# Both k pieces multiplied with x before it is normed, v and q behind them, and warm-up products ahead

## The diff under test

1. The weights of k 0 are issued ahead of x, the parameters by ScalarE's queue, the constants behind the sixth piece.
2. x_hl is first made from x times the norm weight alone, tile by tile as x lands, and both k pieces are multiplied with it. The sums of squares (three engines share the squares and their pair sums, in eight buffers of their own) are multiplied on TensorE between the tiles of k 0.
3. Meanwhile x is normed as before, and x_hl is written a second time, each tile once k 1 has used it. v 0 and q 0 take turns tile by tile on this one. The drained k is multiplied by the token's factor on VectorE.
4. 20 products of ones, 128x128, go into a spare bank ahead of everything.
5. A piece goes to the home with the fewest earlier pieces among those open at the start. The schedule and the shifts of stages are other ones (the first lines and a few of the later ones are shown); x 15, the last full piece, now stands ahead of all of gb. Stage cb waits for one more semaphore.

```diff
@@ -62,6 +62,7 @@
 RAW = 12
 RING = 2
 LEAD = 3
+WARM = 20
 LANE = 32
 POS = P // LANE
 GROUPS = 3
@@ -113,99 +114,99 @@
 
 SCHEDULE = """
 k 0 0:
-q 0 0-3: k_drain 0, dt_parts, k_norm 0, q_drain
-k 1 0: k_drain 1
-v 0 0: k_norm 1, q_norm, v_drain 0
-C 0 0: v_turn 0, q_turn 0, q_turn 1, q_turn 2, conv_taps B 0, v_drain 1
-v 1 0: conv_drain B 0, v_turn 1
-B 0 0: att_score 0, att_score 1
-x 0 0: page_turn 0 0, att_turn 0, att_score 2, att_score 3, conv_drain x 0, conv_silu B 0, att_turn 1, att_pv 0, conv_taps x 0
-x 1 0: att_pv 1
-C 0 1: conv_drain x 1, att_turn 2, att_score 4, conv_taps x 1, att_score 5, att_turn 3, conv_silu x 0, page_turn 1 0, conv_taps x 2, att_pv 2
-x 2 0: conv_drain x 2, att_turn 4, att_score 6, att_score 7, page_turn 0 1, att_turn 5
-C 0 2: att_pv 3, C_drain, conv_silu x 1
-C 0 3: page_turn 1 1
...
+k 1 0:
+v 0 0:
+q 0 0-3: k_square 0, k_square 1, k_norm 0, dt_parts, q_drain, k_norm 1, v_drain 0, q_norm
+v 1 0: v_turn 0, q_turn 0, v_drain 1, q_turn 1, q_turn 2, conv_drain B 0
+B 0 0: conv_taps B 0, conv_silu B 0, v_turn 1, att_score 0, conv_taps x 0, att_score 1
+x 0 0:
+C 0 0: att_score 2, att_turn 0
+C 0 1: page_turn 0 0, conv_drain x 0, att_turn 1, att_pv 0, att_score 3
+x 1 0: att_pv 1, conv_drain x 1, conv_silu x 0, att_turn 2, att_score 4, att_turn 3, att_pv 2, att_score 5
+x 2 0: conv_drain x 2, conv_taps x 1, att_turn 4, att_score 6
+C 0 2:
+C 0 3: att_score 7, att_pv 3, att_turn 5, conv_taps x 2, page_turn 1 0
+x 3 0: page_turn 0 1, page_turn 1 1, att_turn 6, att_pv 4, att_pv 5, conv_drain x 3, c_turn, s_score 0, conv_silu x 2, att_turn 7, C_drain, conv_taps x 3, s_score 1, conv_silu x 1, valid_load, c_taps
+B 1 0: conv_silu x 3, s_weigh, s_score_new, c_silu, att_pv 6
...
-x 15 0: conv_taps x 15, b_turn 3, new_states 2
-pa 0 2: gb_drain, y_norm 0, y_square 3, new_states 3, y_norm 1
-pb 0 3: y_scale 2
-pb 0 6-7 01: y_scale 3
-pb 0 6-7 2: m_turn 0, pb_drain, m_turn 1, m_turn 2
-out 0 2-3 2: out_drain, h2_turn 0, h2_turn 1, h2_turn 2
...
+x 15 0: b_turn 3, y_square 1, conv_taps x 15, y_new 2
+gb 0 0:
+pa 0 2: y_norm 0, y_square 3, y_norm 1, y_scale 0, gb_drain, new_states 3
+pb 0 6-7 01:
+pb 0 6-7 2: m_turn 0, m_turn 1, m_turn 2
+out 0 2-3 2: h2_turn 0, h2_turn 1, y_scale 3, h2_turn 2, y_scale 2, out_drain, x1_root, pb_drain
...
@@ -278,7 +279,7 @@
     return max(here - LEAD, before)
 
 
-SPLITS = [[f for f in range(1, len(FULL_PIECES)) if split_step(f) == s] for s in range(len(STEPS))]
+SPLITS = [[f for f in range(3, len(FULL_PIECES)) if split_step(f) == s] for s in range(len(STEPS))]
 
 
 def stage_step(*stage):
@@ -290,15 +291,15 @@
 
 
 LATER = {
...
 }
 
 
@@ -449,6 +450,8 @@
         q_rows = after_flat[:, 0:GROUPS * CHUNK].rearrange("p (g c) -> p g c", g=GROUPS)
         early.close()
 
+        x_even = [sq[:, 0, 0:WIN], sq[:, 1, 0:WIN], after[:, 0, :], after[:, 1, :]]
+        x_odd = [keep[:, 0, :], keep[:, 1, :], conv_acc[:, 0, 0:WIN], conv_acc[:, 1, 0:WIN]]
         wt = gate_room[:, 0, :].rearrange("p (a t) -> p a t", a=2)
         wt_new = gate_room[0:NS, 1, 0:P]
         v_new = gate_room[0:NS, 1, D // 2:D // 2 + NKV * HD]
@@ -609,7 +612,7 @@
         home_holds = [[] for _ in homes]
         home_of = []
         for p in range(NP):
-            h = min(range(len(homes)), key=lambda h: (home_free[h], h))
+            h = min(range(len(homes)), key=lambda h: (max(home_free[h], 0), len(home_holds[h]), h))
             home_of.append((h, len(home_holds[h])))
             home_holds[h].append(p)
             home_free[h] = split_step(FULL_PIECES.index(p)) if PIECES[p][0] in FULL else LAST_USE[p]
@@ -686,16 +689,19 @@
 
         @block.sync
         def _(sp):
-            for i in range(4):
+            def load_x(i):
                 sp.dma_start(x_in[:, 2 * i:2 * i + 2, :], x_t[:, 2 * i:2 * i + 2, :]).then_inc(sem(f"x_in{i}"), 16)
-            sp.dma_start(par[:, :], params).then_inc(sem("par_in"), 16)
+
             for p in range(NP):
                 wait_home(sp, p)
                 sp.dma_start(weight(p), weights[p]).then_inc(sem(f"home_in{home_of[p][0]}"), 16)
                 if p == 0:
+                    for i in range(KD // 2):
+                        load_x(i)
+                elif p == 5:
                     sp.dma_start(const[:, :], consts).then_inc(sem("const_in"), 16)
                     sp.dma_start(wdt[:, :, :], w_dt).then_inc(sem("wdt_in"), 16)
-                elif p == 4:
+                elif p == 8:
                     sp.dma_start(conv_old[:, :, :], conv_state).then_inc(sem("conv_old_in"), 16)
                     sp.dma_start(dt_par[:, 0:2], dt_params).then_inc(sem("dt_par_in"), 16)
             store_rows(sp, 0)
@@ -712,6 +718,9 @@
             pool.memset(conv_src[:, :, 0:HALO], 0.0).then_inc(sem("conv_zeros"), 1)
             pool.memset(x_own_t[:, :, C_M:LANES], 0.0)
             pool.memset(att[:, :, MINE:LANES], 0.0).then_inc(sem("own_padded"), 1)
+            for i in range(KD // 2):
+                pool.wait_ge(sem(f"x_in{i}"), 16)
+                pool.tensor_tensor(x_odd[i], x_in[:, 2 * i + 1, :], x_in[:, 2 * i + 1, :], ALU.mult).then_inc(sem("x_odd_squared"), 1)
             in_page = PAGE // STEP
             pool.dma_start(page_no[:, 0:1], pages[0].unsqueeze(1).to_broadcast([PAGES, in_page])).then_inc(sem("pages_in"), 16)
             pool.dma_start(row_no[:, 0:1], row_in_page[0:in_page, 0].unsqueeze(0).to_broadcast([PAGES, in_page])).then_inc(sem("pages_in"), 16)
@@ -755,7 +764,7 @@
                     if n >= KD:
                         pool.wait_ge(sem("y_begun"), n // PG - 1)
                     elif n < KD // 2:
-                        pool.wait_ge(sem("x_split"), KD)
+                        pool.wait_ge(sem("x_split"), 2 * KD)
                         x_in_free(pool)
                     else:
                         for a in range(2):
@@ -840,14 +849,17 @@
         @block.tensor
         def _(pe):
             pe.wait_ge(sem("cols_made"), 1)
-            for i in range(KD // 2):
-                pe.wait_ge(sem("x_squared"), i + 1)
+            for _ in range(WARM):
+                pe.matmul(W[3][:, 0:P], ones, ones)
+
+            def x_squares(i):
+
+                pe.wait_ge(sem("x_pair_squared"), i + 1)
                 for h in range(2):
-                    mm = pe.matmul(spare(("x_ss", h))[:, 0:HALF], ones, conv_acc[:, i % 2, h * HALF:(h + 1) * HALF], start=i == 0, stop=i == KD // 2 - 1)
+                    cols = slice(h * HALF, (h + 1) * HALF)
+                    mm = pe.matmul(spare(("x_ss", h))[:, 0:HALF], ones, x_odd[i][:, cols], start=i == 0, stop=i == KD // 2 - 1)
                     if i == KD // 2 - 1:
                         mm.then_inc(is_full(("x_ss", h)), 1)
-                if i < KD // 2 - 1:
-                    mm.then_inc(sem("x_summed"), 1)
 
             def full_product(outs, w, k, start, stop):
 
@@ -932,21 +944,35 @@
                     pe.wait_ge(sem("lo_made"), f + 1)
                 if f == 0:
                     pe.wait_ge(sem("x_split"), k + 1)
+                elif f == 2:
+                    pe.wait_ge(sem("x_split"), KD + k + 1)
                 w = [half[:, f % RING, k * P:(k + 1) * P] for half in (w_hi, w_lo)]
                 mm = full_product([bank(u, h)[:, 0:HALF] for h in range(2)], w, k, k == 0, k == KD - 1)
                 if k == KD - 1:
                     mm.then_inc(sem("step_done"), 1)
+                elif f == 1:
+                    mm.then_inc(sem("x_raw_used"), 1)
 
             def full_step(s):
 
                 for k in range(KD):
                     full_tile(s, k)
 
-            def first_steps():
+            def raw_steps():
 
                 for k in range(KD):
                     full_tile(0, k)
-                    own_tile(1, k // PAIR, k % PAIR)
+                    if k % 2:
+                        x_squares(k // 2)
+                full_step(1)
+
+            def normed_steps():
+
+                full_tile(2, 0)
+                for k in range(KD):
+                    if k + 1 < KD:
+                        full_tile(2, k + 1)
+                    own_tile(3, k // PAIR, k % PAIR)
 
             def turn_lanes(out, rows):
 
@@ -1254,10 +1280,12 @@
                         y_old=y_old, y_new=y_new, new_states=new_states, y_norm=y_norm, h2_turn=h2_turn, x1_root=x1_root, open_mixer=open_mixer)
             for s, step in enumerate(STEPS):
                 if s == 0:
-                    first_steps()
-                elif step.what in FULL:
+                    raw_steps()
+                elif s == 2:
+                    normed_steps()
+                elif s > 3 and step.what in FULL:
                     full_step(s)
-                elif s > 1:
+                elif s > 3:
                     own_step(s)
                 for name, *a in stages(s, "pe"):
                     if name in work:
@@ -1288,14 +1316,29 @@
                     wait_step(act, FIRST_USE[FULL_PIECES[f - RING]])
```

(163 more changed lines are left out.)

## The program it belongs to

```python
def hybrid_layer(x, k_past, v_past, conv_state, ssm_state, p):
    h = rmsnorm(x, p['norm1_w'])
    proj = h @ p['w_in']
    q, k, v, z, xbc, dt, ga, gb = jnp.split(proj, _split_points(IN_SIZES), axis=-1)
    q = rmsnorm(q.reshape(b, T, N_Q_HEADS, HEAD_DIM), p['q_norm_w']).reshape(...)
    k = rmsnorm(k.reshape(b, T, N_KV_HEADS, HEAD_DIM), p['k_norm_w'])
    ...
    attn = stick_breaking_attention(q, k_all, v_all, sb_bias, past)
    xbc, conv_new = causal_conv(xbc, conv_state, p['conv_w'], p['conv_b'])
    xs, Bm, Cm = jnp.split(jax.nn.silu(xbc), ...)
    y, ssm_new = ssd_chunked(xs, dt, A, Bm, Cm, ssm_state)
    y = (y + d_skip * xs) * jax.nn.silu(z)
    y = rmsnorm(y, p['ssd_norm_w'])
    merged = jax.nn.sigmoid(ga) * (attn @ p['w_pa']) + jax.nn.sigmoid(gb) * (y @ p['w_pb'])
    x = x + merged @ p['w_out']
    h2 = rmsnorm(x, p['norm2_w'])
    return x + (jax.nn.silu(h2 @ p['w_gate']) * (h2 @ p['w_up'])) @ p['w_down'], ...
```

## Where the time went without the edit

| what | value |
|---|---|
| time, median of 3 runs | 480.37 us (475.95 to 537.02) |
| the profiled execution, its own time | 481.07 us |
| its span (slowest core) | 479.3 us |
| TensorE matmuls, busy | 443.7 us (93%) |
| TensorE weight loads, busy | 330.2 us (69%) |
| VectorE busy | 216.7 us (45%) |
| ScalarE busy | 136.0 us (28%) |
| GpSimd busy | 85.1 us (18%) |
| bytes moved by the DMA engines | 96.85 MB, mean 202 GB/s |

### Profiler output for the unedited kernel

How to read it: one execution, slowest core, us unless ns; L and a number is a source line. 1 busy time by engine, 2 the same in 40 slices (tenths; PEclk the granted TensorE clock), 3 DMA queues, 4 the chain that set the end, 5 groups by cost and what they waited for, 6 DMA issues and landing times.

```text
span 479.3 us, 12695 instructions; the slowest of 8 cores (470.1 to 479.3 us)
## 1 busy us (share of the span) xinstructions
PE 443.7 (93%) x5511; PEld 330.2 (69%) x5511; DVE 216.7 (45%) x370; ACT 136.0 (28%) x287; POOL 85.1 (18%) x168
## 2 busy tenths in 40 slices
PE   3499779999999999999999999999999999997897
PEld 2255768888978887747879777856556587555654
DVE  3561143676798684474548774472701101011000
ACT  2420451647463457420504313121200300000000
POOL 2270000122231064020115222040420000000000
PEclk9999799999999999998999999999999999999999
DMA  7597595212413954123651382689999999999981
GB/s 193 172 289 234 160 320 198 84 46 89 133 19 121 261 179 135 44 89 102 203 159 46 108 265 74 239 237 334 300 318 330 333 336 290 344 334 331 308 298 30
DMA packets 27431, 96.85 MB, mean 202 GB/s; under 512 B 3664, under 2 KB 4240, under 8 KB 27120
## 3 DMA queue, kind: packets, MB, share of 16 engines
q1 hardware_dynamic: 25296, 89.93, 59.4%
q0 software_dynamic: 1888, 5.96, 4.1%
q10 hardware_dynamic: 192, 0.15, 0.1%
HBM read 93.41 MB, written 2.61 MB: 200 GB/s over the span
## 4 chain that ended last, share of the span: by engine, by line
PE 78%; issue 4%; ACT 1%; DVE 1%; POOL 0%; ACTq 0%; POOLq 0%; DVEq 0%
PE product_bank L913 37%; PE product_bank L856 8%; PE product_bank L857 8%; PE product_bank L859 8%; PE spare_bank L1204 2%; PE spare_bank L1225 2%; PE spare_bank L1216 1%; PE spare_bank L1027 1%; PE spare_bank L1191 1%; PE spare_bank L1046 1%; PE spare_bank L1166 1%; PE spare_bank L1034 1%; PE spare_bank L1065 1%; PE spare_bank L954 1%; PE spare_bank L1235 1%
## 5 line engine op out<-in xcount | busy, mean ns | idle before, releaser
L856 PE MATMUL product_bank<-x_hl,w_hi 128*128 128x260 f32 x384 | 106.2, 297 | 4.2 <-DVE x_hl L1653 4.1
L857 PE MATMUL product_bank<-x_hl,w_hi 128*128 128x260 f32 x384 | 101.9, 286 | 0.0
L856 PEld LDWEIGHTS product_bank<-x_hl,w_hi 128*128 128x128 f32 x384 | 73.8, 192 | 11.9 <-issue 9.9
L859 PE MATMUL product_bank<-x_hl,w_lo 128*128 128x260 f32 x384 | 78.4, 286 | 0.0
L857 PEld LDWEIGHTS product_bank<-x_hl,w_hi 128*128 128x128 f32 x384 | 73.8, 192 | 1.1 <-issue 1.0
L913 PE MATMUL product_bank<-w_raw,x_own_t 128*32 128x256 f32 (+1 forms) x1152 | 66.8, 379 | 1.1 <-issue 1.1
L859 PEld LDWEIGHTS product_bank<-x_hl,w_lo 128*128 128x128 f32 x384 | 60.2, 192 | 0.0
L1628 DVE TENSOR_TENSOR w_lo<-w_raw,w_hi 128x1024 fp32r<-128x1024 f32 x24 | 29.8, 1244 | 56.2 <-ACT w_hi L1289 56.2
L913 PEld LDWEIGHTS product_bank<-w_raw,x_own_t 128*32 128x32 f32 x1152 | 35.2, 113 | 27.5 <-issue 9.9
L1790 DVE SCALAR_TENSOR_TENSOR conv_acc<-conv_src,par,conv_acc 128x523 f32<-128x523 f32 x60 | 48.0, 800 | 2.1
L1289 ACT ACTIVATE w_hi<-w_raw 128x1024 fp32r<-128x1024 f32 x24 | 25.5, 1064 | 37.5 <-PE product_bank L859 19.8
(11 more groups left out here) (286 smaller groups left out, 706.9 us busy)
## 6 DMA issues: line engine op xcount, KB each, us to landing
w_raw<-weights SPq DMA_DIRECT2D x110, 512.0 KB, 8.3
mixer_room<-weights SPq DMA_DIRECT2D x21, 512.0 KB, 20.1
w_after<-weights SPq DMA_DIRECT2D x14, 512.0 KB, 18.2
w_in_x<-weights SPq DMA_DIRECT2D x9, 512.0 KB, 18.8
x_in<-weights SPq DMA_DIRECT2D x6, 512.0 KB, 20.3
x_in<-x_t SPq DMA_DIRECT2D x4, 520.0 KB, 7.5
conv_acc<-weights SPq DMA_DIRECT2D x3, 512.0 KB, 18.8
b_t<-weights SPq DMA_DIRECT2D x3, 512.0 KB, 19.8
```

Of the source, the lines that this page charges most:

```text
L856: pe.matmul(out, w[0], x_hl[:, k, 0, cols], start=start, stop=False)
L857: pe.matmul(out, w[0], x_hl[:, k, 1, cols], start=False, stop=False)
L859: mm = pe.matmul(out, w[1], x_hl[:, k, 0, h * HALF:(h + 1) * HALF], start=False, stop=stop)
```

## Expected

TensorE bounds the kernel, filling 443.7 of 479.3 us. About 10.5 us from early k pieces plus 5 to 7 from waits, less perhaps 1 for the middle, gave about 16 us less: 464 us, 456 to 473.

## Timing with the edit

Faster: a run takes 3.6% less time than it did.

The changed kernel takes 461.74 us in the median (459.82 to 463.78), and its ratio to the kernel before is 0.9637, with a 95% interval of 0.9585 to 0.9688: 3.6% less time, some 17 us. Times are medians of all executions, while the ratios leave out the slow ones, such as that of 537.02 us of the kernel before (the others have a median of 479.17 us) and one of 495.36 us in the experiment without the ones. The profiled execution took 462.02 us, its slowest core spans 460.1 us.

What follows compares the result with a forecast made beforehand.

Steps and rivals of the forecast that it cites:

- both k pieces hide in the idle start: Start of the kernel: first k piece hides behind x landing, second behind sums, root and norm; about 10.5 us gained.
- now share the early transfers: Early transfers: the weights share them, so second k piece guessed near 21 us, v with q near 27.
- the wait of 3.74 us: Before the first sum for k's norm: TensorE waited for drained k to be squared; part of 5 to 7 us.
- 5 to 7 us: Behind the start: gain from waits of 3.74 and 3.46 us and slow matmuls after them, k drained under v and q.
- a wait of 3.46 us for a chain of norms: Behind the start: TensorE waited 3.46 us for a chain of norms; counted within the 5 to 7 us.
- 1 us for the rearranged stages: Middle of the kernel: the rearranged middle costs perhaps 1 us.
- the saturated transfers of the end: Kernel's end: transfers saturated at 328 GB/s, but starting when buffers come free behind TensorE, so moving forward with it.
- The loss that the forecast feared: Tail transfers stay put or middle waits of some 3 us open: about 483 us; within 2% 0.24, slower 0.04.

## Afterwards

### Why the prediction was right in its time, and where its reasons missed

The time forecast was 464 us, 456 to 473, faster by over 2%; 461.74 was measured. The ratios of the six combinations, all to the kernel before (a home is a buffer for one piece of weights; order is that of the stages from the fifth step on):

| | old homes, old order | unused homes, old order | unused homes, new order |
|---|---|---|---|
| x normed ahead of the first product | 1 | 0.9906 | 0.9759 |
| k pieces on x not normed | 1.0001 | 0.9698 | 0.9637 |

The main cause of the gain is two parts together: the products of both k pieces with x not yet normed, while TensorE was idle before, and the rule that gives a piece of weights an unused buffer first. With both, and the old order of stages behind, the kernel reaches 0.9698, 14.4 of about 17.3 us. The early products need the rule: without it, and with the old order behind, they leave the kernel at 1.0001, while the rule alone gives 4.5 us (0.9906). The new order with the old buffer rule was not run.

1. The forecast said that both k pieces hide in the idle start, with the second piece at 21 us and v at 27, worth 10.5 us. In the changed kernel they start at 21.76 and 27.69 us, and on top of the rule of buffers the early products are worth 9.9 us with the old order of stages behind (0.9906 to 0.9698) and 5.8 us with the new one (0.9759 to 0.9637); the intervals leave open how far the two differ. So the size is right with the old order and rather high in the finished kernel. But the forecast took it for granted that the weights would be there; of them it says only that they "now share the early transfers". That step was not argued, and it rests on the rule of buffers: with the old rule and the early products the first four pieces queue up for one buffer, five pieces are issued between 8.58 and 29.80 us, ScalarE waits 21.08 us for one, and the gain is zero. The change's line on unused buffers had no term in the sum.
2. Making the same products wait for the root of x, with all else kept, gave 468.77 us (0.9789 against 0.9637): by this run the overlap itself is worth 7.3 us in the finished kernel.
3. The forecast put the wait of 3.74 us on the drain and squaring of k, and its end on scaling k under v and q: 5 to 7 us for this and a wait of 3.46 us for a chain of norms. The cause of the first wait was another. ScalarE goes through its work in order, and the drain of the first k piece (k 0, its copy out of TensorE's bank) stood behind the split of the first v piece (v 0) into a high and a low half, which waited 5.48 us for its weights. They were issued only at 43.91 us, because v 0 had been given the buffer of the second k piece (k 1), and k 1 itself was split late (41.56 us), because its weights had stood in the queue behind a piece held until 18.48 us by the buffer of k 0. With one line changed, the buffer rule, and k drained and squared exactly as before, that wait is gone and the kernel takes 472.6 us, 4.5 us less. The 5 to 7 us were read from the slowest core, with its 3.74 us; over the eight cores this wait is 1.44 to 4.10 us, and at the second sum for the norm of k the rule gains 3.4 us in the median over cores.
4. The forecast charged 1 us for the rearranged stages. No such cost shows. With x normed first they gain 7.0 us (0.9906 to 0.9759); with the early products no gain is shown beyond noise (0.9698 to 0.9637, intervals overlapping, 462.45 and 461.74 us). The wait of 3.46 us for norms belongs here: with x normed first and the new order, the products of the second v piece stand between the norms and the turning of v and q, and it is gone, so that between 60 and 80 us TensorE idles 0.2 us, where it idles 4.5 us on six of the eight cores with the buffer rule alone. Where the rest of the 7.0 us comes from stays open. In the changed kernel 2.31 us are left of that wait.
5. The forecast said that the saturated transfers of the end move forward with TensorE. They do: the output projection starts 19.1 us earlier and the span ends 19.2 us earlier, on the slowest cores. The loss that the forecast feared, new waits of some 3 us in the middle, did not come: between 80 and 320 us TensorE idles 1.8 us, and 2.2 before.
6. The 20 products of ones ahead of everything had no term. Without them the kernel took 464.32 us (0.9708, 0.9657 to 0.9759), which is not clear of 0.9637. Without them k 0 starts with matmuls of 0.42 instead of 0.28 us. Most of that hides behind the landing of x: the median core is 0.3 us later at the second sum for k. And what they buy does not last: on five of eight cores TensorE waits 2.35 to 3.98 us behind them, and the granted clock between 12 and 16 us is 0.57 to 0.75.

The clock behaves as the trace of before had shown: 0.42 us matmuls after an idle start, 0.28 once TensorE has been busy; these are its two levels of 1.2 and 2.4 GHz. The Trainium skill, "TensorE: Matmul & The Clock Gate", Part 1, says that an idle array runs at half clock until activity releases it; this case agrees, as 20 products ahead let the first k tile run at 0.28 us.

So the total came out near partly by luck. In one order of adding them the measured parts are 4.5 us for the buffer rule, 9.9 for the early products and 2.9 (not clear of noise) for the order; the forecast had 10.5 for the early products, 5 to 7 for waits that it put down to the drain and the norms of k, and a cost of 1. The term of 5 to 7 us stood in for the buffer rule and the order, which had none, and without that rule, which the forecast never mentions, its main term came to nothing with the old order behind.

### What to carry to other kernels

When a change makes an engine start earlier, follow each input back through its queue to what holds that queue: a queue that issues in order passes one held buffer on to all behind it, and to whatever stands behind the wait on the receiving engine. In an allocator, "free at step 0" and "never used" are not the same: reuse costs a wait as long as unused buffers exist. And the wait shown on the slowest core is its own; look at the other cores before a wait is put into a sum.

### What the runs showed of the hardware

In the kernel without the 20 products of ones, core 6 ran for 16 us with matmuls slower by one part in five, though TensorE was never idle there. The stretch, from the windows of that core:

```profile
27.00:43.00 16.00, 16.00 (x170) 10.42 (x169) 12.62 (x26) 5.44 (x9) 10.38 (x16) 0.82 0.76 257
```

The granted clock is 0.82, between the two levels, and a group of 24 matmuls of q takes 1.79 instead of 1.50 us. Core 7 shows it in the same run, and cores 6 and 7 of the kernel whose first products waited for the root of x do as well (0.81 from 37 to 49 us, 1.00 on the other six). The Trainium skill, "TensorE: Matmul & The Clock Gate", Part 1, tells of a peak-current limiter that takes a die to 13/16 of the clock, 0.81, when three of its cores run dense matmuls. The size agrees with 0.82.
